# Expert gathers regrouped as 32 tokens x 4 slots, summed on four column tiles of TensorE

### What is the reference?

```python
x = layer_norm(DEEPNORM_ALPHA * x + merged @ w_out[l], ln_mix_gain[l], ln_mix_bias[l])
...
half_vals, half_idx = lax.top_k(half_scores, PEER_TOPK)          # 16 of 128, twice per head
top_scores, top_pos = lax.top_k(cand_scores, PEER_TOPK)          # 16 of 256
experts = jnp.take_along_axis(cand_idx, top_pos, axis=-1)
gates = jax.nn.softmax(top_scores, axis=-1).astype(x.dtype)
...
down = jnp.take(expert_down, eb, axis=0)                         # [tokens, 8, 16, 1024]
up = jnp.take(expert_up, eb, axis=0)
act = jax.nn.gelu(jnp.einsum("phkd,pd->phk", down, xb), approximate=False)
return jnp.einsum("phk,phkd->pd", gb * act, up)
...
x = layer_norm(DEEPNORM_ALPHA * x + y, ln_ffn_gain[l], ln_ffn_bias[l])
```

### What was edited?

A gather now holds 32 tokens x 4 slots. To that end `expert` and `gate` are dealt out anew between the four quadrants of 32 partitions after they are computed (`deal`), and `x1` is laid out four times, once for each quadrant of tokens, each spread over all 128 partitions (`lay`). The matrix made from `hact` has 32 columns instead of 128, and its matmul writes 32 partitions of the accumulator, one quadrant for each of the four gathers of two groups. TensorE takes all groups, two at a time, and frees four buffers together. VectorE's additions are gone; alpha times x1 is added at the end of a tile. The woven-in ranking steps come every 3 groups instead of every 4, and `kept_scores` lies in the memory of `vr` and `swish`.

```diff
-TAIL_AT = [HEAD + 4 * n for n in range(len(TAIL))]
+TAIL_AT = [HEAD + 3 * n for n in range(len(TAIL))]
...
+    c[:, C_FOLD:C_END] = np.tile(np.eye(Q), (NQ, 1))
...
-        kept_scores = sb("kept_scores", [P, PH, 2, NK])
+        kept_scores = [half.rearrange("p (h a n) -> p h a n", h=PH // 2, a=2) for half in (
+            vr[:, :, :].rearrange("p t n -> p (t n)"), swish.rearrange("p t n -> p (t n)"))]
...
 (GpSimd, before a gather)
-                        let_go, value = used_before(b, g)
-                        pool.wait_ge(let_go, value)
+                        pool.wait_ge(up_done, used_before(b, g))
...
 (ScalarE, weigh)
-                if g in ON_VECTOR:
-                    return
-                n = ON_TENSOR.index(g)
                 act.wait_ge(gated, at(b, GROUPS, g + 1))
-                if n > 1 or started(b):
-                    act.wait_ge(up_done, at(b, len(ON_TENSOR), n - 1))
+                if g > 3 or started(b):
+                    act.wait_ge(up_done, at(b, GROUPS, g // 2 * 2 - 2))
                 for i in range(PAIR):
-                    ins = act.activation(diag[:, n % 2, i, :], ident, ACT.Copy, scale=hact[:, g % DEPTH, i:i + 1])
+                    ins = act.activation(diag[:, g // 2 % 2, g % 2 * PAIR + i, :], fold, ACT.Copy, scale=hact[:, g % DEPTH, i:i + 1])
...
 (TensorE, up)
-                if g in ON_VECTOR:
+                if g % 2 == 0:
                     return
...
-                for i in range(PAIR):
-                    buf = buffer(g, i)
-                    for n in range(2):
-                        last = pe.matmul(acc[:, t, n * 512:n * 512 + 512], diag[:, ON_TENSOR.index(g) % 2, i, :],
-                                         rows[:, buf, 1, n * 512:n * 512 + 512],
-                                         start=s0 + i == 0, stop=s0 + i == SLOTS - 1, skip_group_check=True)
-                last.then_inc(up_done, 1)
+                for n in range(2):
+                    for c in range(NQ):
+
+                        last = pe.matmul(acc[quadrant(c), t, n * 512:n * 512 + 512], diag[:, g // 2 % 2, c, :],
+                                         rows[:, buffer(g - 1 + c // PAIR, c % PAIR), 1, n * 512:n * 512 + 512],
+                                         start=s0 == 0, stop=s0 == SLOTS - NQ, skip_group_check=True)
+                last.then_inc(up_done, 2)
...
 (VectorE)
+            def deal(to, table):
+
+                for c in range(NQ):
+                    for s in range(NQ):
+                        ins = dve.tensor_copy(to[quadrant(s)].rearrange("p (q c) -> p q c", c=NQ)[:, :, c],
+                                              table[quadrant(c)].rearrange("p (q s) -> p q s", s=NQ)[:, :, s])
+                return ins
+
+            def lay(t, first):
+
+                for c in (first, first + 1):
+                    for s in range(NQ):
+                        ins = dve.tensor_copy(laid[quadrant(s), c, :], x1[quadrant(c), t, :])
+                ins.then_inc(x1_laid, 1)
...
-                dve.tensor_tensor(out, total[:, :], acc[:, t, :], ALU.add).then_inc(acc_read, 1)
+                dve.scalar_tensor_tensor(out=out, in0=out, scalar=ALPHA, in1=acc[:, t, :],
+                                         op0=ALU.mult, op1=ALU.add).then_inc(acc_read, 1)
...
-                    ins = dve.tensor_tensor_reduce(rows[:, buf, 0, :], rows[:, buf, 0, :], x1[:, t, :], 1.0, 0.0,
+                    ins = dve.tensor_tensor_reduce(rows[:, buf, 0, :], rows[:, buf, 0, :], laid[:, first + i, :], 1.0, 0.0,
                                                    ALU.mult, ALU.add, hdot[:, g % DEPTH, i:i + 1])
...
-            def add(b, g):
+            def turn_over(b, g, more=True):
+
+                if g % TGROUPS < TGROUPS - 2 or (g >= TGROUPS and not more):
                     return
...
+                if g % TGROUPS == TGROUPS - 2:
+                    dve.wait_ge(published, at(b, TILES, g // TGROUPS + 2))
+                dve.wait_ge(dots_done, at(b, GROUPS, g + 1))
+                lay((g // TGROUPS + 1) % TILES, g % 2 * PAIR)
...
+            dve.wait_ge(published, 1)
+            lay(0, 0)
+            lay(0, PAIR)
             head(0)
```

More of the change, by code:

```diff
@@ L48 @@
 PLACE = [j for r in range(_ROUNDS) for j in range(RING // PAIR - ((r + 1) * _SHORT // _ROUNDS > r * _SHORT // _ROUNDS))]
[L49 to L52, removed]
+Q = 32
+NQ = P // Q
 WRING = 2
@@ L99 @@
 BUF_PAIRS = [len(range(b, len(STREAM), WRING)) for b in range(WRING)]
-C_IDENT, C_DIST, C_RMASK, C_QDEC, C_KDEC, C_IOTA, C_END = np.cumsum([0, P, 2 * P, RH * P, RH * P, RH, TOPK]).tolist()
+C_IDENT, C_DIST, C_RMASK, C_QDEC, C_KDEC, C_IOTA, C_FOLD, C_END = np.cumsum([0, P, 2 * P, RH * P, RH * P, RH, TOPK, Q]).tolist()
 R_MG, R_MB, R_FG, R_FB, R_GN, R_SINK, R_END = np.cumsum([0, D, D, D, D, RH * P, AH]).tolist()
@@ L122, in constants @@
         c[:, C_KDEC + h] = np.exp((P - 1 - pos) * lg[h])
-    c[:, C_IOTA:C_END] = np.arange(TOPK)[None, :]
+    c[:, C_IOTA:C_FOLD] = np.arange(TOPK)[None, :]
+    c[:, C_FOLD:C_END] = np.tile(np.eye(Q), (NQ, 1))
     return c
@@ L145, in build @@
         kdec = const[:, C_KDEC:C_IOTA]
-        iota = const[:, C_IOTA:C_END]
+        iota = const[:, C_IOTA:C_FOLD]
+        fold = const[:, C_FOLD:C_END]
         par = sb("par", [P, R_END])
@@ L195, in build @@
         gsum = sb("gsum", [P, 2, PH])
+        ranked = sb("ranked", [P, SLOTS], U32)
+        weighed = sb("weighed", [P, SLOTS])
         expert = sb("expert", [P, TILES, SLOTS], U32)
@@ L198, in build @@
         x1 = sb("x1", [P, TILES, D])
-        total = sb("total", [P, D])
+        laid = sb("laid", [P, NQ, D])
         hdot = sb("hdot", [P, DEPTH, PAIR])
         hact = sb("hact", [P, DEPTH, PAIR])
-        diag = sb("diag", [P, 2, PAIR, P])
+        diag = sb("diag", [P, 2, NQ, Q])
         fstats = sb("fstats", [P, 2, 6])
@@ L223, in build @@
         up_done, acc_read = sem("up_done"), sem("acc_read")
-        total_step = sem("total_step")
+        x1_laid = sem("x1_laid")
         out_ready, stored = sem("out_ready"), sem("stored")
@@ L263, in arrived, with quadrant @@
             return at(b, 16 * PLACE.count(PLACE[g]), 16 * PLACE[:g + 1].count(PLACE[g]))
[L265 to L272, removed]
+        def quadrant(n):
+            return slice(n * Q, (n + 1) * Q)
         def used_before(b, g):
@@ L280, in used_before @@
                 b, n = b - 1, max(m for m in range(GROUPS) if PLACE[m] == PLACE[g])
-            return (total_step, on_vector(b, n)) if n in ON_VECTOR else (up_done, on_tensor(b, n))
+            return at(b, GROUPS, n + 1)
         def settle(eng):
@@ L430, in mixer @@
                             act.wait_ge(experts_published, at(b, TILES, 0))
-                        act.activation(kept_scores[:, h].rearrange("p a n -> p (a n)"), bank[:, 2 * NK:], ACT.Copy).then_inc(scores_kept, 1)
+                        act.activation(kept_scores[h // 4][:, h % 4].rearrange("p a n -> p (a n)"), bank[:, 2 * NK:], ACT.Copy).then_inc(scores_kept, 1)
                     elif kind == "query":
@@ L443, in weigh @@
                 act.wait_ge(dots_done, at(b, GROUPS, g + 1))
-                if g - DEPTH in ON_VECTOR:
-                    act.wait_ge(total_step, on_vector(b, g - DEPTH))
                 act.activation(hact[:, g % DEPTH, :], hdot[:, g % DEPTH, :], ACT.Gelu).then_inc(gelu_done, 1)
@@ L662, in up @@
             def up(b, g):
-                if g in ON_VECTOR:
+                if g % 2 == 0:
                     return
-                t, s0 = g // TGROUPS, (g % TGROUPS) * PAIR
-                if g % TGROUPS == 0 and started(b):
+                t, s0 = g // TGROUPS, (g - 1) % TGROUPS * PAIR
+                if g % TGROUPS == 1 and started(b):
                     pe.wait_ge(acc_read, at(b, TILES, t - 1))
-                pe.wait_ge(diag_ready, on_tensor(b, g))
-                for i in range(PAIR):
-                    buf = buffer(g, i)
-                    for n in range(2):
-                        last = pe.matmul(acc[:, t, n * 512:n * 512 + 512], diag[:, ON_TENSOR.index(g) % 2, i, :],
-                                         rows[:, buf, 1, n * 512:n * 512 + 512],
-                                         start=s0 + i == 0, stop=s0 + i == SLOTS - 1, skip_group_check=True)
-                last.then_inc(up_done, 1)
+                pe.wait_ge(diag_ready, at(b, GROUPS, g + 1))
+                for n in range(2):
[4 more added lines that the diff above has]
+                last.then_inc(up_done, 2)
             def head(b):
@@ L911, in mixer @@
                         for half in range(2):
-                            top16(val[:, half, h, :], idx[:, half, h, :], kept_scores[:, h, half, :],
+                            top16(val[:, half, h, :], idx[:, half, h, :], kept_scores[h // 4][:, h % 4, half, :],
                                   rest[:, half, :])
@@ L933, in mixer @@
                         dve.wait_ge(step, count())
```

(38 more changed lines are left out.)

### What does the profiler show before the change?

How to read it: one execution, slowest core, us unless ns; L and a number is a source line. 1 busy time by engine, 2 the same in 40 slices (tenths; PEclk the granted TensorE clock), 3 DMA queues, 4 the chain that set the end, 5 groups by cost and what they waited for, 6 DMA issues and landing times.

```text
span 3306.4 us, 34871 instructions
## 1 busy us (share of the span) xinstructions
PE 2766.6 (84%) x9920; PEld 1689.0 (51%) x9920; DVE 2263.4 (68%) x5001; ACT 828.0 (25%) x2776; POOL 1134.6 (34%) x1028
## 2 busy tenths in 40 slices
PE   8988688999889788999888888989988975666666
PEld 7877445666555444665655344656654422222222
DVE  2226688855778688865588678775678778866654
ACT  2001143222222234222222224222222322222222
POOL 0000343334333343343333433333333444444442
PEclk9999889999999989999999998999999987788889
DMA  4342899999999999999999999989999999999997
GB/s 167 115 153 98 364 395 390 380 409 426 415 401 395 426 394 374 396 403 423 426 382 406 414 405 361 418 367 423 426 393 403 389 425 415 404 406 420 423 425 332
DMA packets 170559, 1238.81 MB, mean 375 GB/s; under 512 B 18928, under 2 KB 19056, under 8 KB 20208
## 3 DMA queue, kind: packets, MB, share of 16 engines
q0 software_dynamic: 147456, 1073.81, 78.5%
q1 hardware_dynamic: 21744, 158.42, 12.0%
q10 hardware_dynamic: 1152, 4.19, 0.3%
HBM read 1232.16 MB, written 4.19 MB: 374 GB/s over the span
## 4 chain that ended last, share of the span: by engine, by line
PE 36%; DMA 28%; DVE 18%; issue 12%; POOL 3%; ACT 3%; DVEq 0%; POOLq 0%; ACTq 0%; SPq 0%
DMA rows<-rows_dram,expert 28%; PE ps L673 18%; PE ps L530 9%; DVE rows L1034 4%; PE ps L525 3%; POOL rows L344 3%; PE ps L635 2%; DVE total L1048 2%; PE ps L622 1%; DVE rest L718 1%; ACT diag L459 1%; DVE onehot L930 1%; DVE onehot L925 1%; DVE part_e L932 1%; ACT hact L449 1%
## 5 line engine op out<-in xcount | busy, mean ns | idle before, releaser
L673 PE MATMUL ps<-rows,diag 128*128 128x512 f32 x3392 | 1645.0, 637 | 435.7 <-ACT diag L459 435.2
L344 POOL DMA_INDIRECT rows<-rows_dram,expert x1024 | 1134.4, 1108 | 2138.3 <-PE ps L673 818.0
L1034 DVE CUSTOM_DVE_ANT_0 rows<-rows,x 128x1024 f32<-128x1024 f32 x1024 | 1229.3, 1224 | 668.8 <-DMA rows<-rows_dram,expert 632.6
L673 PEld LDWEIGHTS ps<-rows,diag 128*128 128x128 f32 x3392 | 672.4, 204 | 1303.9 <-issue 747.5
L530 PE MATMUL ps<-xT,weights 128*128 128x256 f32 x2880 | 643.3, 382 | 18.0 <-DMA weights<-weights_dram 8.2
L530 PEld LDWEIGHTS ps<-xT,weights 128*128 128x128 f32 x2880 | 550.2, 192 | 124.5 <-issue 44.5
L446 ACT ACTIVATE hact<-hdot 128x2 f32<-128x2 f32 x512 | 103.7, 203 | 1786.8 <-DVE hdot L1034 1786.4
L459 ACT ACTIVATE diag<-const,hact 128x128 f32<-128x128 f32 x848 | 294.2, 394 | 114.9 <-PE ps L673 80.1
L449 ACT ACTIVATE hact<-hact,gate 128x1 f32<-128x1 f32 x1024 | 245.6, 286 | 16.8
L1048 DVE SCALAR_TENSOR_TENSOR total<-rows,hact,total 128x1024 f32<-128x1024 f32 x176 | 225.9, 1284 | 3.6
L525 PEld LDWEIGHTS ps<-weights,xT 128*128 128x128 f32 x1152 | 131.4, 192 | 6.8 <-issue 6.6
(11 more groups left out here) (133 smaller groups left out, 1357.8 us busy)
## 6 DMA issues: line engine op xcount, KB each, us to landing
weights<-weights_dram SPq DMA_DIRECT2D x140, 1024.0 KB, 8.9
rows<-rows_dram,expert POOLq DMA_INDIRECT x1024, 11.4
xT<-xT_dram SPq DMA_DIRECT2D x4, 1024.0 KB, 4.9
x1n<-xn_dram SPq DMA_DIRECT2D x4, 1024.0 KB, 13.2
out_dram<-x ACTq DMA_DIRECT2D x8, 512.0 KB, 9.0
par<-par_dram SPq DMA_DIRECT2D x1, 2308.0 KB, 15.1
const<-const_dram SPq DMA_DIRECT2D x1, 714.0 KB, 8.2
keys<-keys_dram SPq DMA_DIRECT2D x1, 128.0 KB, 14.9
```

Source lines behind the costliest of these rows:

```text
L344: pool.indirect_dma_start(out=rows[:, buf].rearrange("p a d -> p (a d)"), out_offset=None, in_=rows_d, in_offset=bass.IndirectOffsetOnAxis ...
L673: last = pe.matmul(acc[:, t, n * 512:n * 512 + 512], diag[:, ON_TENSOR.index(g) % 2, i, :], rows[:, buf, 1, n * 512:n * 512 + 512], start= ...
L1034: ins = dve.tensor_tensor_reduce(rows[:, buf, 0, :], rows[:, buf, 0, :], x1[:, t, :], 1.0, 0.0, ALU.mult, ALU.add, hdot[:, g % DEPTH, i:i ...
```

### What were the times without the change?

| | before |
|---|---|
| median of 3 runs (lowest to highest) | 3313.6 us (3311.37 to 3314.89) |
| the profiled execution: its time, its span | 3308.23 us, 3306.4 us |
| TensorE busy (matmul) | 2766.6 us, 84% |
| VectorE busy | 2263.4 us, 68% |
| ScalarE busy | 828.0 us, 25% |
| GpSimd busy | 1134.6 us, 34% |
| gather queue's share of the 16 DMA engines | 78.5% (1073.81 MB) |
| queue of the weights' loads, its share | 12.0% (158.42 MB) |
| mean granted clock of TensorE | 0.928 |

### What did the forecast say?

DMA was taken to bound the kernel from the first gather on: 60 us won of 120 us of holes, less about 12 us at the start and 5 us at tile turns, 43 us net, gave 3,270 us, range 3,200 to 3,330.

### What happened to the run time?

Change in run time: +2.0%.

The changed kernel takes 3,377.7 us (median of 4 runs, 3,369.57 to 3,380.24) against 3,312.48 us before (4 runs, 3,307.52 to 3,314.89): a ratio of 1.0198, interval 1.0183 to 1.0212. The prediction said 3,270 us, 3,200 to 3,330. The time went the other way, and lies outside the range.

A forecast was written before the change was run, and what follows sets the result against it.

The forecast's parts named there:

- From the first gather on, the 16 DMA engines set the pace.: Gather phase: DMA moves 426 GB/s at a share of 1.01 in full windows, kept busy by 128 gathers a tile.
- The change moves the same bytes, so only DMA's holes can be won.: Gather phase: with bytes unchanged, only DMA's holes, which lie where VectorE is busiest, can be won.
- 120 us of holes: Gather phase: about 403 GB/s mean over 2,952 us against some 420 reachable; 120 us at most, half to be won.
- Holding an even group's buffers about 5 us longer is less harm than an addition two groups later.: Gather ring: even group's buffers are held about 5 us longer, less than the 10 us of an addition two groups later.
- The last ranking steps end earlier, a gain.: Woven-in ranking on VectorE: the last tail steps end at group 44; no separate size was given.
- The copies of x1, 104 us of VectorE and about 12 plus 5 us of time.: 128 copies of 32x1024, 13 us a tile in two bursts; lost time about 12 us at start, 5 at tile turns.
- The small copies: VectorE's small copies beside those of x1: some 20 us, some of them ahead of the first gather.
- The four column tiles overlap, about half the old price.: TensorE: four 32-column matmuls overlap, taking about half of 1,986 us for all groups, under the DMA's pace.
- The rival in which the tiles don't overlap,: TensorE needs about 6.1 us a group against DMA's 4.9 in some 336 groups: about 3,650 us; slower altogether 0.18.
- The milder rival,: Gather ring: copies' bursts and groups held in twos drain it, 3,340 us; part of the 0.18 for slower.

### Why was the prediction wrong, and where it was right?

**The main cause of the slowdown: buffers come free in fours.** The changed kernel waits for two groups before it issues their matmuls, so that all four column tiles of TensorE are filled. With nothing changed but the matmuls issued after each group, on two column tiles, the kernel took 3,302.15 us instead of 3,377.7 us, 0.9956 of the time before instead of 1.0198. The ring has ten buffers. An even group's two wait for the odd group's gathers, its dot products, its gelu, and for whatever the mixer has put into TensorE's queue in between; GpSimd's waits were 7.0 us each on average, one of them 17.51 us, against 4.4 us with single groups. The DMA engines, which set the pace, stood idle for 61 us less in the run with single groups, 53 of them in the three blocks that have a mixer beside the gathers; the packets took another 11 us less. The same edit raised TensorE's mean granted clock from 0.763 to 0.843. How much of the 75 us is the second group's wait, and how much the slower matmuls, was not separated.

**The second cause: 128 bytes.** The change adds 32 columns to the constants, which are the first tensor in SBUF and are declared ahead of the gathered table in memory. Everything behind them moves by 128 bytes in each partition, and, if memory is laid out in the order of declaration, by 16 KB there. The kernel before with 32 unused columns in that place, and nothing else, took 3,334.93 us against 3,308.11 us, ratio 1.0084. Its gather packets of 8 KB took 318.7 ns on average instead of 315.6, with 53% instead of 97% at exactly 309 ns. With single groups and the 32-column matrix made on the core, behind all other tensors, the change takes 3,266.8 us, ratio 0.9873, with 97.8% of the packets at 309 ns. Whether it is the place in SBUF or the place in memory wasn't separated.

Step by step:

- *"From the first gather on, the 16 DMA engines set the pace."* Right. TensorE's busy time fell from 2,766.6 to 2,002.0 us and the kernel got slower. With single groups it was 2,300.4 us and the kernel was faster.
- *"The change moves the same bytes, so only DMA's holes can be won."* The bytes are the same, 1,073.81 MB of gathers, but the time of a byte was taken as fixed. It was not: the packets took 31 us longer in the changed kernel, nearly half of the loss between the profiled runs, and the shift of the tensors alone, in the kernel before, added 27 us. This step failed too.
- *120 us of holes.* Oversized. Taken from GB/s against 420, it mixed two things: 61 us in which the DMA engines were idle between the first and the last gather, and 54 us in which packets ran longer than 309 ns. With single groups and the tensors in their old place, the change won 26 us of the first and 13 us of the second.
- *Holding an even group's buffers about 5 us longer is less harm than an addition two groups later.* This is the step that turned the sign. It compared one buffer's hold in a quiet stretch. Where the mixer's parts stand ahead of the matmuls in TensorE's queue, both groups wait behind them. Every pair of groups is held in this way, while the additions touched 88 groups of 512. It costs time where the mixer runs: in the last block of gathers, which has no mixer, freeing in fours added only 8 of the 61 us of idle time. Measured: 75 us for freeing in fours instead of twos. The removal of the additions was worth something, as forecast: with single groups and tensors in their old place the DMA engines were idle for 26 us less than before the change, and the window from 629 to 670 us rose from 318 to 426 GB/s.
- *The last ranking steps end earlier, a gain.* Wrong by itself. In the kernel before, steps every 3 groups instead of every 4 cost 0.5% (3,332.33 us): the window from 465 to 547 us falls from 366 to 338 GB/s, that from 629 to 670 us rises from 318 to 390, and over the whole run the DMA engines idle 26 us more.
- *The copies of x1, 104 us of VectorE and about 12 plus 5 us of time.* The size was right: 87.6 us busy (684 ns each instead of 815), and leaving them out took the ratio from 1.0198 to 1.0147, some 16 us. They cost it in small pieces along the run and not at the start, so the place was wrong; the first gather came 4 us later than before. The small copies were put at some 20 us and took 53 us, so VectorE's busy time fell by 79 us and not by 100.
- *The four column tiles overlap, about half the old price.* The direction was right, the size too careful. In the changed kernel sixteen instructions, two groups, took 1.92 us from 923.65 us on; in the kernel before, eight of one group took 3.70 us, so the overlap is 2 x 3.70 / 1.92 = 3.9. The Trainium skill, "TensorEngine Tiling (Array Packing)", section "Theoretical Speedup", has up to 4x for a dimension of at most 32; the trace agrees. In all, these matmuls were busy 776.4 us, where half of the 1,986 us was expected. The line of the kernel before:

```profile
3002.76 3.70 PE L673 MATMUL ps<-rows,diag 128*128 128x512 f32 x8 [1.17 <-ACT diag L459]
```

- *The rival in which the tiles don't overlap,* about 3,650 us, did not happen. Its price doesn't follow from its own terms either: 336 groups at 6.1 us instead of 4.9 are 403 us more, some 3,717 us.
- *The milder rival,* bursts and groups held in twos that drain the ring, was what happened, the groups more than the bursts. It was priced at 3,340 us, and with the 27 us of the shift it would have been near the measured time. It shared a chance of 0.18 with all that is slower, since the hold was worked out for one buffer and not for the queue.

The net of the forecast, 3,270 us, is close to the 3,266.8 us of the change with single groups and the tensors in their old place. That is luck and no credit to the prediction: it knew that the kernel of the diff frees in fours, put that at next to nothing and the moved tensors at nothing, and so arrived at the time of another kernel.

### What carries over to other kernels?

When a ring of buffers feeds the bound resource, ask of each change how many buffers come free at once and behind what they stand in their engine's queue; filling an array better is worth nothing if the engine isn't the limit, and here waiting to fill it cost 75 us. When packets of equal size take a longer or a more scattered time than before, look at what moved: put new constants behind the large tensors, or measure the kernel before with the same padding. And take holes from the DMA engines' idle time, not from bandwidth against its best, since the second also holds packets that took longer, here 54 us of them.

### What did the runs show of the hardware that was not expected?

- **A shift of the tensors, by 128 bytes in each partition, slows packets while gathers of 8 KB rows run.** The gathers' packets went from 97% at 309 ns to 53%, the others mostly at 311 to 322 ns, and from 425 to 420 GB/s in a stretch where the DMA engines never idle. It stayed whichever tokens and slots were gathered together, and with or without column tiling. The weights' packets of 8 KB were slowed with them (98% to 49% at 309 ns), but not before the first gather (84% and 82%), although their target is shifted there too. The Trainium skill, "DMA: Bandwidth & Descriptors", section "How a descriptor splits into AXI transactions", has a descriptor that doesn't start at a multiple of 256 bytes begin its first transaction at the boundary below, where the unused bytes still cost time. Whether that is at work here no run shows, as the absolute addresses aren't in the traces; the weights' packets before the first gather speak against it as the whole cause.
- **TensorE's granted clock was lower where it had less to do.** The mean was 0.928 before (2,766.6 us busy), 0.763 in the changed kernel (2,002.0 us), 0.843 with single groups (2,300.4 us). Sixteen instructions of the column tiles took 3.64 us at 912.98 us, after TensorE had waited 5.79 us and done two microseconds of transposes, and 1.92 us at 923.65 us, right behind 7.17 us of the mixer's matmuls. The windows of these two stretches, busy us of the engines, then granted clock, DMA share, GB/s:

```profile
912.98:916.62 3.64, 3.64 (x18) 0.66 (x17) 2.62 (x6) 2.39 (x9) 0.00 (x0) 0.51 0.00 0
923.65:925.57 1.92, 1.92 (x18) 0.48 (x17) 0.84 (x2) 0.60 (x1) 0.00 (x0) 1.00 0.99 393
```

  They are the two levels, 1.2 and 2.4 GHz. So part of what the tiles save in a quiet stretch is given back, and buffers come free 1.7 us later; what this alone costs the kernel wasn't measured.
- **A copy takes as long for 32 partitions as for 128.** The 128 copies of 32x1024 took 684 ns each, the 8 copies of 128x1024 in the same kernel 691 ns. The 815 ns of the kernel before are the mean of 8 copies that took 694 to 933 ns. So laying x1 out by quadrants, eight copies at a time, takes eight times as long as one whole copy:

```profile
L1001 DVE COPY x<-x1n 128x1024 f32<-128x1024 f32 x8 | 5.5, 691 | 0.1
```

- **Packets over 330 ns became fewer with single groups:** their excess over 309 ns was 54 us of each DMA engine's time before, 61 us in the changed kernel, and 41 us in both kernels with single groups. Why is open.
